# First stage of a decoder layer on eight cores: one product taken ahead of a normalisation, the last four tiles normalised together, narrow keys in one buffer row, last keys turned a product later

## The chip, the cores and the metric

The kernel runs as one program on the 8 cores of one Trainium2 chip. Each core owns 256 of the 2048 positions. It computes everything its own positions need, also the keys, values and recurrent state of the positions ahead of them, so no data passes between the cores. The metric is the time of the slowest core in microseconds (us); the time of a kernel is the median over its runs. Engines are named as in the profile: PE (TensorE, matmuls), PEld (its weight loads), DVE (VectorE), ACT (ScalarE), POOL (GpSimd), SP (the engine that only issues transfers here).

## The reference

One layer: normalise and modulate x, project it with one matrix, run three causal mixers, merge them, project again, add the residual and normalise. The first stage of the kernel computes the part cut out here.

```python
mod = (c @ w_mod[l] + b_mod[l])[:, None, :]
shift, scale, gate = jnp.split(mod.astype(jnp.float32), 3, axis=-1)
h = (_standardize(x) * (1.0 + scale) + shift).astype(dt)
proj = h @ w_in[l]
(q_a, k_a, v_a, z_a, q_b, f_b, i_b, z_b, ...) = jnp.split(proj, splits, axis=-1)
# HGRN2: f = lb + (1-lb) sigmoid(f_pre); k = 1 - f
# new_state = exp(b_end) * state + sum_s k_dec[s] v[s]
```

`k_a` and `v_a` are the keys and values of stick-breaking attention, `f_b` and `i_b` the forget gates and inputs of the recurrence; the first stage makes all four for every position and carries the recurrence's state up to the core's own positions.

## The kernel before

The program has three stages, each closed by a barrier of all engines: `prefix`, `mixers`, `attention_and_output`. The change touches `prefix` alone. Each fp32 matrix is held as a high and a low part, and each product is three passes of matmuls (`three_passes`, line 84).

**Products.** `prefix` runs 104 products in the order of the list `PRODUCTS`; the program speaks of product n. Products 0 to 19 are keys ("k", `N_KEYS` is 20): chunk c = n // 4 of the positions by block b = n % 4 of the columns. Chunks 0 to 2 hold 512 positions, chunks 3 and 4 hold 256 (narrow keys: products 12 to 19). Products 20 to 51 are values ("v"), one tile of 128 positions each. Then twice, for two pairs of heads: ten forget products ("f", 52 to 61 and 78 to 87; the first two of each ten belong to the core's own positions, the other eight are listed in `F_PRE`) and sixteen input products ("i", 62 to 77 and 88 to 103; the first two belong to the own positions). A product goes to one of four accumulators in PSUM, `acc[n % 4]`, so PE may begin product n only when product n - 4 has been taken out.

**Taking out.** ACT takes a product to the buffer `ev[n % 2]` (`take`, lines 513 for keys, 516 for values, 520 for forget gates, 522 for inputs), DVE makes the low part of keys and values (`take_low`, lines 696 and 699), and ACT issues the store to HBM (`store`, line 532 for keys, two transfers each; 535 values; 542 inputs). The instruction order of ACT is: take n, then store n - 1. An `ev` buffer has two rows of 512 numbers. A wide key fills both, high part in row 0 and low part in row 1, so take n waits until the store of n - 2, which used the same buffer, has landed. Narrow keys and values are `paired`: two products live in one `ev` buffer at a time, in two places, and take n waits for the store of n - 4. Before the change a narrow key's place is a half of the columns, across both rows; a value's place is one whole row. Hence `free_buffer` has a special wait for products 20 and 21, the first values behind keys: they wait for the stores of 18 and 19 as well.

**Normalising and turning.** x comes in tiles of 128 positions, loaded by SP. `LN_STEPS` groups them in six steps: step 3 is tiles 8 to 11 (chunk 2), step 4 tiles 12 and 13 (chunk 3), step 5 tiles 14 and 15 (chunk 4). In a step DVE makes the statistics (line 652), ACT the root (`roots`, line 445), DVE the inverse, and then each scales half of the tiles (`normalise`, line 451, on ACT). PE turns a chunk by 128 x 128 transposes (`turn_x`, line 345), eight column groups k, woven into products 7 (chunk 2), 11 (chunk 3) and 14 (chunk 4). ACT and DVE modulate each turned group out of one of four PSUM banks (`modulate`, lines 479, 482, 484; `low_part`, lines 684, 687), standing in their order ahead of products 6, 10 and 12; the fifth group of a chunk needs the first one's bank. The load of chunk 3's and 4's tiles is issued when chunk 2 is turned.

**State.** A forget product below the own positions goes from ACT over DVE (four operations) to POOL (`decay`, line 849), PE turns the result (`turn_keys`, line 354) two products later, and ACT takes it to `kT` (line 551). The input products are multiplied with `kT` by `add_state` (line 370), one product after their own. The weights of the next units are split on ACT, DVE and POOL (lines 70 and 76) after the last product that reads the old ones, and SP then loads the ones after (line 278).

Of the kernel before, what the change touches and what calls it, by code (L numbers as in the profile page):

```python
# [19 lines left out]
F32R = mybir.dt.float32r  # L20
# [5 lines left out]
P = 128  # L26
# [111 lines left out]
F_PRE = [n for n in range(NPROD) if PRODUCTS[n][0] == "f" and PRODUCTS[n][3] < NC - 1]  # L138
F_ALL = [n for n in range(NPROD) if PRODUCTS[n][0] == "f"]
I_PRE = [n for n in range(NPROD) if PRODUCTS[n][0] == "i" and PRODUCTS[n][3] < NTP]  # L140
DMAS = [{"k": 2, "v": 1, "f": int(c == NC - 1), "i": int(c >= NTP)}[kind] for kind, _, _, c in PRODUCTS]


# [5 lines left out]
def place(n):  # L149

    return n % 2 + 2 * (n // 2 % 2) if paired(n) else n % 2


def stored_by(n):

    return 16 * sum(DMAS[m] for m in range(n + 1) if place(m) == place(n))


def prefix(nc, sem, g, w, par, x, w_all, w_mod, scr):
    with ExitStack() as ctx:  # L160
# [71 lines left out]

            return min(4 * c + 4, 4 * LAST_PRE + 2 + 2 * (c - LAST_PRE)) if c >= LAST_PRE else 4 * c + 4

        def key_cols(n):
            width = CHUNKS[PRODUCTS[n][3]][1]
            at = width * (place(n) // 2)
            return slice(at, at + width)

        def x_tile(t):  # L240

# [86 lines left out]
        def _(pe):  # L328
# [89 lines left out]
            for n in range(WB + 2, NPROD):  # L418
                kind, u, b, c = PRODUCTS[n]
                products([n], (lambda k: [(TURN_IN[n], k)]) if n in TURN_IN else None)  # L420
                if n == GATE_END + 2:
                    residual_gate()

                if keys < len(F_PRE) and F_PRE[keys] <= n - 2:
                    turn_keys(keys)
                    keys += 1
                if states < len(I_PRE) and I_PRE[states] <= n - 1:
                    add_state(states)
                    states += 1
# [3 lines left out]
        def _(act):  # L433
# [39 lines left out]
            def modulate(c, k):  # L473
                m = KD * c + k
                if c == 0:
                    act.wait_ge(mod_ready, k + 1)
                act.wait_ge(turned, m + 1)
                if c < IN_PSUM:
                    nc.scalar.activation(turn_bank(m)[:], turn_bank(m)[:], ACT.Identity, scale=mod[:, 1, k:k + 1],
                                         bias=mod[:, 0, k:k + 1]).then_inc(y_done, 1)  # L480
                    act.wait_ge(y_done, m + 1)
                    nc.scalar.activation(h(0, c, k), turn_bank(m)[:], ACT.Copy).then_inc(h_hi_done, 1)
                else:
                    nc.scalar.activation(h(0, c, k), turn_bank(m)[:, 0:CHUNKS[c][1]], ACT.Identity, scale=mod[:, 1, k:k + 1],
                                         bias=mod[:, 0, k:k + 1]).then_inc(h_hi_done, 1)

            def free_buffer(n):

                pairs = n >= 4 and paired(n) and paired(n - 2)
                m = n - 4 if pairs else n - 2  # L490
                if pairs and PRODUCTS[n][0] != PRODUCTS[n - 2][0]:
                    act.wait_ge(stored[place(n - 2)], stored_by(n - 2))
                if n >= 4 and paired(n - 4) and not paired(n):
                    act.wait_ge(stored[place(n - 4)], stored_by(n - 4))
                if m < 0:
                    return
                if DMAS[m]:
                    act.wait_ge(stored[place(m)], stored_by(m))
                elif PRODUCTS[m][0] == "f":
                    act.wait_ge(kd_turned, F_PRE.index(m) + 1)  # L500
                else:
                    act.wait_ge(i_used, I_PRE.index(m) + 1)

            def take(n):
                kind, u, b, c = PRODUCTS[n]
                if n == N_KEYS:
                    act.wait_ge(rest_loaded, 32)
                act.wait_ge(acc_done, n + 1)
                free_buffer(n)
                e, a = ev[n % 2], acc[n % NACC]  # L510
                if kind == "k":
                    width = CHUNKS[c][1]
                    ins = nc.scalar.activation(e[:, 0, key_cols(n)].bitcast(F32R), a[:, 0:width], ACT.Copy)
                elif kind == "v":
                    out = e[:, place(n) // 2, :].rearrange("p (h l d) -> p h l d", h=4, l=2)[:, :, 0, :]
                    ins = nc.scalar.activation(out.bitcast(F32R), a[:, 0:UW].rearrange("p (h d) -> p h d", h=4), ACT.Copy,
                                               scale=mask[:, c:c + 1])
                elif kind == "f":
                    width = CHUNKS[c][1]
                    ins = nc.scalar.activation(e[:, 0, 0:width], a[:, 0:width], ACT.Sigmoid)  # L520
                else:
                    ins = nc.scalar.activation(e[:, 0, 0:UW], a[:, 0:UW], ACT.Copy, scale=mask[:, c:c + 1])
                ins.then_inc(taken, 1)

            def store(n):
                kind, u, b, c = PRODUCTS[n]
                e, s = ev[n % 2], stored[place(n)]
                if kind == "k":
                    act.wait_ge(low_taken, n + 1)
                    at, width = CHUNKS[c]  # L530
                    for part in range(2):
                        nc.scalar.dma_start(scr["k"][part, b * P:(b + 1) * P, at:at + width], e[:, part, key_cols(n)]).then_inc(s, 16)
                elif kind == "v":
                    act.wait_ge(low_taken, n + 1)
                    nc.scalar.dma_start(scr["v"][:, c, b * 512:(b + 1) * 512], e[:, place(n) // 2, :]).then_inc(s, 16)
                elif kind == "f" and c == NC - 1:
                    act.wait_ge(f_done, F_ALL.index(n) + 1)
                    hd = 2 * ((u - 4) // 2) + b
                    nc.scalar.dma_start(scr["f"][:, hd, :], e[:, 0, 0:OWN]).then_inc(s, 16)
                elif kind == "i" and c >= NTP:  # L540
                    act.wait_ge(taken, n + 1)
                    nc.scalar.dma_start(scr["i"][:, c - NTP, b * UW:(b + 1) * UW], e[:, 0, 0:UW]).then_inc(s, 16)
# [33 lines left out]
            for n in range(NPROD):  # L576
                kind, u, b, c = PRODUCTS[n]
                if n == 2:
                    for k in range(2, KD):
                        modulate(1, k)  # L580
                        if k in (2, 3):
                            store(k - 2)
                if n in MODULATE_AT:
                    store(n - 1)
                    for k in range(KD):
                        modulate(MODULATE_AT[n], k)
                if n == WB:
                    roots(3)
                    normalise(3)
                if n == N_KEYS + 2:  # L590
                    lower_bound()
                take(n)
                if n > 2 and n not in MODULATE_AT:
                    store(n - 1)
                if kind == "k" and b < 2 and c == LAST_PRE - 1:
                    roots(4 + b)
                    normalise(4 + b)
                for j in range(4, SPLIT_HERE):
                    if LAST_OF[A_PIECES[j][0] - 2] == n:
                        split(j)  # L600
                if keys < len(F_PRE) and F_PRE[keys] <= n - 2:
                    take_keys(keys)
                    keys += 1
            store(NPROD - 1)
# [4 lines left out]
        def _(dve):  # L609
# [80 lines left out]
            def take_low(n):  # L690
                kind, u, b, c = PRODUCTS[n]
                dve.wait_ge(taken, n + 1)
                e, a = ev[n % 2], acc[n % NACC]
                if kind == "k":
                    width = CHUNKS[c][1]
                    ins = nc.vector.tensor_tensor(e[:, 1, key_cols(n)], a[:, 0:width], e[:, 0, key_cols(n)], ALU.subtract)
                else:
                    parts = e[:, place(n) // 2, :].rearrange("p (h l d) -> p h l d", h=4, l=2)
                    ins = nc.vector.scalar_tensor_tensor(parts[:, :, 1, :], a[:, 0:UW].rearrange("p (h d) -> p h d", h=4),  # L699
                                                         mask[:, c:c + 1], parts[:, :, 0, :], ALU.mult, ALU.subtract)  # L700
                ins.then_inc(low_taken, 1)
# [63 lines left out]
            for n in range(NPROD):  # L765
# [13 lines left out]
                    for k in range(KD):  # L779
                        low_part(MODULATE_AT[n], k)  # L780
                if kind in "kv":
                    if kind == "k" and b < 2 and c == LAST_PRE - 1:
                        statistics(4 + b)
                        variance(4 + b)
                        invert(4 + b)
                    take_low(n)
                    i, r = divmod(n - GATE_AT, GATE_STEP)
                    if r == 0 and 0 <= i < KD:
# [1225 lines left out]
```

## Time and profile before

| | us |
|---|---|
| median of 3 runs | 804.72 |
| lowest, highest | 803.29, 805.97 |
| profiled execution, its own time | 802.96 |
| its span (slowest core, core 0) | 801.3 |
| fastest core in it | 791.1 |

The span runs from the first to the last instruction of the slowest core, here core 0. The profiled execution has one row per instruction; waits are inferred from semaphore events, and PE's busy time overlaps from one matmul to the next. Times in views are microseconds from the start of the core's span unless marked ns.

### The profile page before, as it was taken

The numbers are of one execution on the slowest core, as the hardware profiler recorded it, in microseconds if no ns is written. First come the engines' busy times: TensorE is split into PE (matmuls) and PEld (weight loads), VectorE is DVE, ScalarE is ACT, GpSimd is POOL, SyncE is SP. The second block draws the span as 40 slices with busy tenths as digits, with TensorE's granted clock in tenths as the row PEclk, the third lists the DMA queues.
The fourth block names the chain that finished last, engine by engine and source line by source line (L and its number), as shares of the span: only waits on it lengthen the run. The fifth ranks groups of instructions, "written<-read, shape, count | busy, mean of one in ns | idle before, by whom it ended". The sixth has DMA issues, their size and how long they took to land. (4 is left out here: it accounts for less than half of the span.)

```text
span 801.3 us, 13563 instructions; the slowest of 8 cores (791.1 to 801.3 us)
## 1 busy us (share of the span) xinstructions
PE 747.6 (93%) x5476; PEld 702.0 (88%) x5476; DVE 444.6 (55%) x636; ACT 334.5 (42%) x549; POOL 224.3 (28%) x231
## 2 busy tenths in 40 slices
PE   3769999899999999999999899998899999999995
PEld 2557779899999889998899899998899999999995
DVE  5787463143234330023400189959687987898587
ACT  5465644222112131121311232444587777777441
POOL 0000021202102120011300355401376767697120
PEclk9999999999999999999999999999999999999998
DMA  8993643664423010010010558494477595683572
GB/s 252 329 310 90 157 124 120 198 212 146 169 80 93 1 60 7 1 66 1 16 51 2 161 158 222 125 246 143 133 182 191 144 231 147 185 214 103 158 198 118
DMA packets 52720, 111.01 MB, mean 139 GB/s; under 512 B 4913, under 2 KB 26417, under 8 KB 51634
## 3 DMA queue, kind: packets, MB, share of 16 engines
q1 hardware_dynamic: 38832, 90.22, 39.4%
q10 hardware_dynamic: 13826, 19.93, 8.1%
q8 instruction: 43, 0.70, 0.4%
q14 instruction: 19, 0.16, 0.1%
HBM read 89.16 MB, written 18.87 MB: 135 GB/s over the span
## 5 line engine op out<-in xcount | busy, mean ns | idle before, releaser
L84 PE MATMUL a_acc<-w_hi,a_hp_hi 128*128 128x256 f32 x448 | 129.6, 289 | 2.7 <-DVE a_ev L699 2.7
L84 PE MATMUL a_acc<-w_lo,a_hp_hi 128*128 128x256 f32 x448 | 127.2, 284 | 0.0
L84 PE MATMUL a_acc<-w_hi,a_hp_lo 128*128 128x256 f32 x448 | 127.2, 284 | 0.0
L76 POOL TENSOR_TENSOR w_lo<-w_raw,w_hi 128x1024 fp32r<-128x1024 f32 x25 | 61.1, 2443 | 170.3 <-ACT w_hi L70 170.3
L84 PE MATMUL a_acc<-a_hp_hi,w_hi 128*128 128x512 f32 (+1 forms) x256 | 99.1, 387 | 6.8 <-DVE a_hp_lo L684 6.5
L84 PE MATMUL a_acc<-a_hp_lo,w_hi 128*128 128x512 f32 (+1 forms) x256 | 95.0, 371 | 0.0
L84 PE MATMUL a_acc<-a_hp_hi,w_lo 128*128 128x512 f32 (+1 forms) x256 | 95.0, 371 | 0.0
L84 PEld LDWEIGHTS a_acc<-w_hi,a_hp_hi 128*128 128x128 f32 x448 | 85.5, 191 | 3.1 <-DVE a_ev L699 3.1
L1911 POOL TENSOR_TENSOR c_hit<-c_hit,c_left 128x512 f32<-128x512 f32 (+1 forms) x64 | 75.3, 1179 | 43.8 <-DVE c_left L1780 42.3
L84 PEld LDWEIGHTS a_acc<-w_lo,a_hp_hi 128*128 128x128 f32 x448 | 85.3, 190 | 0.0
L84 PEld LDWEIGHTS a_acc<-w_hi,a_hp_lo 128*128 128x128 f32 x448 | 85.2, 190 | 0.0
L84 PE MATMUL b_acc<-ho_hi,w_hi 128*128 128x256 f32 (+1 forms) x256 | 75.0, 293 | 4.9 <-DVE w_lo L76 2.9
L70 ACT ACTIVATE w_hi<-w_raw 128x1024 fp32r<-128x1024 f32 x66 | 67.7, 1054 | 27.0 <-PE b_acc L84 13.9
L84 PE MATMUL b_acc<-ho_hi,w_lo 128*128 128x256 f32 (+1 forms) x256 | 73.8, 288 | 0.0
L84 PE MATMUL b_acc<-ho_lo,w_hi 128*128 128x256 f32 (+1 forms) x256 | 73.5, 287 | 0.0
L1780 DVE TENSOR_TENSOR_SCAN c_left<-c_z,c_left,c_hit 128x512 f32<-128x512 f32 x48 | 61.4, 1279 | 20.3 <-ACT c_z L1693 15.4
L76 DVE TENSOR_TENSOR w_lo<-w_raw,w_hi 128x1024 fp32r<-128x1024 f32 x41 | 62.1, 1524 | 17.4 <-ACT w_hi L70 17.0
L84 PEld LDWEIGHTS a_acc<-a_hp_hi,w_hi 128*128 128x128 f32 x256 | 48.9, 191 | 15.4 <-DVE a_hp_lo L684 6.5
L804 DVE COPY state<-a_st 128x128 f32<-128x128 f32 x4 | 1.0, 286 | 103.6 <-PE a_st L370 103.6
L84 PE MATMUL c_acc<-ho_hi,w_hi 128*128 128x256 f32 x192 | 54.4, 283 | 2.4 <-PEq L1957 2.4
L84 PEld LDWEIGHTS a_acc<-a_hp_hi,w_lo 128*128 128x128 f32 x256 | 48.9, 191 | 8.7
L84 PEld LDWEIGHTS a_acc<-a_hp_lo,w_hi 128*128 128x128 f32 x256 | 49.1, 192 | 6.9
(262 smaller groups left out, 1886.8 us busy)
## 6 DMA issues: line engine op xcount, KB each, us to landing
w_raw<-in_w_all SPq DMA_DIRECT2D x66, 512.0 KB, 5.5
a_wm<-in_w_mod SPq DMA_DIRECT2D x16, 512.0 KB, 17.5
values<-a_ev ACTq DMA_DIRECT2D x32, 256.0 KB, 2.3
b_raw<-in_w_all SPq DMA_DIRECT2D x16, 512.0 KB, 4.2
a_arena<-in_x SPq DMA_DIRECT2D x12, 512.0 KB, 8.1
keys<-a_ev ACTq DMA_DIRECT2D x24, 256.0 KB, 3.8
a_arena<-in_w_mod SPq DMA_DIRECT2D x8, 512.0 KB, 5.1
k_hl<-keys SPq DMA_DIRECT2D x8, 512.0 KB, 8.1
```

What stands on the lines that cost most here:

```text
L70: return nc.scalar.activation(w["hi"][unit % 2][:, cols], w["raw"][place][:], ACT.Copy)
L76: return engine.tensor_tensor(w["lo"][unit % 2][:, cols], w["raw"][place][:], w["hi"][unit % 2][:, cols].bitcast(F32), ALU.subtract)
L84: mm = nc.tensor.matmul(out, a, b, start=start and n == 0, stop=stop and n == 2)
L804: nc.vector.tensor_copy(state[:, 2 * b + hd, :], st_ps[hd][:, 0:P]).then_inc(state_done, 1)
L1780: nc.vector.tensor_tensor_scan(to[:, 0:width][:, ::-1], miss[:, 0:width][:, ::-1], hit[u % HITS][:, 0:width][:, ::-1], start, ALU.mult, AL ...
L1911: nc.gpsimd.tensor_tensor(hit[u % HITS][:, 0:width], hit[u % HITS][:, 0:width], to[:, 1:width + 1], ALU.mult).then_inc(a_done, 1)
```

## The change

Four edits, all in `prefix`.

1. ACT's program: at product 4, `take(4)` and `store(3)` now stand ahead of `roots(3)` and `normalise(3)`. 
2. Steps 4 and 5 of the normalisation, which stood at products 8 and 9, now both stand at product 8. On DVE they stand ahead of `take_low(8)`. On ACT they stood behind take 8 and take 9 and now stand ahead of take 8.
3. A narrow key keeps its high and low part side by side in one row of `ev`, the row that is its place. A value behind it uses the same rows, and the special wait for products 20 and 21 is gone.
4. The last of each eight turned key blocks (`F_PRE` index 7 and 15, products 61 and 87) is turned three products after its own and not two. ACT's `take_keys` moves along.

```diff
+def keys_due(i):
+
+    return F_PRE[i] + (3 if i % (2 * LAST_PRE + 2) == 2 * LAST_PRE + 1 else 2)
...
-        def key_cols(n):
-            width = CHUNKS[PRODUCTS[n][3]][1]
-            at = width * (place(n) // 2)
-            return slice(at, at + width)
+        def key_part(n, part):
+
+            if CHUNKS[PRODUCTS[n][3]][1] <= 256:
+                return ev[n % 2][:, place(n) // 2, part * 256:(part + 1) * 256]
+            return ev[n % 2][:, part, :]
...
-                if keys < len(F_PRE) and F_PRE[keys] <= n - 2:
+                if keys < len(F_PRE) and keys_due(keys) <= n:
                     turn_keys(keys)
...
-                if pairs and PRODUCTS[n][0] != PRODUCTS[n - 2][0]:
-                    act.wait_ge(stored[place(n - 2)], stored_by(n - 2))
...
+                if n == N_KEYS + 2:
+                    lower_bound()
+                if kind == "k" and b == 0 and c == LAST_PRE - 1:
+                    for s in (4, 5):
+                        roots(s)
+                        normalise(s)
+                take(n)
+                if n > 2 and n not in MODULATE_AT:
+                    store(n - 1)
                 if n == WB:
                     roots(3)
                     normalise(3)
-                if n == N_KEYS + 2:
-                    lower_bound()
-                take(n)
-                if n > 2 and n not in MODULATE_AT:
-                    store(n - 1)
-                if kind == "k" and b < 2 and c == LAST_PRE - 1:
-                    roots(4 + b)
-                    normalise(4 + b)
...
-                    if kind == "k" and b < 2 and c == LAST_PRE - 1:
-                        statistics(4 + b)
-                        variance(4 + b)
-                        invert(4 + b)
+                    if kind == "k" and b == 0 and c == LAST_PRE - 1:
+                        for s in (4, 5):
+                            statistics(s)
+                            variance(s)
+                            invert(s)
                     take_low(n)
```

The uses of `key_cols` in take, `take_low` and store became `key_part`; ACT's call of `take_keys` has the same new condition as PE's `turn_keys`.

ACT around product 4, before. The names: `a_ev` is the buffer `ev`, `a_acc` an accumulator, `a_ve` and `a_std` the variance and its root, `a_arena` holds x's tiles, `a_low_taken` counts `take_low`, `a_stored0` the stores that free a place.

```order
L532 DMA keys<-a_ev0 128x512 [waits a_low_taken]
L532 DMA keys<-a_ev0 128x512
L445 ACTIVATE a_std<-a_ve 128x4 [waits a_ve_done]
L451 ACTIVATE a_arena<-a_arena,a_shift,a_rstd 128x1024 [waits a_shift_done]
L451 ACTIVATE a_arena<-a_arena,a_shift,a_rstd 128x1024
L513 ACTIVATE a_ev0<-a_acc0 128x512 [waits a_stored0,a_acc_done]
L532 DMA keys<-a_ev1 128x512 [waits a_low_taken]
L532 DMA keys<-a_ev1 128x512
L513 ACTIVATE a_ev1<-a_acc1 128x512 [waits a_stored1,a_acc_done]
```

The same place after the change:

```order
L538 DMA keys<-a_ev0 128x512 [waits a_low_taken]
L538 DMA keys<-a_ev0 128x512
L519 ACTIVATE a_ev0<-a_acc0 128x512 [waits a_stored0,a_acc_done]
L538 DMA keys<-a_ev1 128x512 [waits a_low_taken]
L538 DMA keys<-a_ev1 128x512
L453 ACTIVATE a_std<-a_ve 128x4 [waits a_ve_done]
L459 ACTIVATE a_arena<-a_arena,a_shift,a_rstd 128x1024 [waits a_shift_done]
L459 ACTIVATE a_arena<-a_arena,a_shift,a_rstd 128x1024
L519 ACTIVATE a_ev1<-a_acc1 128x512 [waits a_stored1,a_acc_done]
```

Take 4 and the two transfers of store 3 moved from behind the root and the two scaled tiles to ahead of them.

ACT around products 8 and 9, before (the first row is take 8):

```order
L513 ACTIVATE a_ev0<-a_acc0 128x512 [waits a_stored0,a_acc_done]
L532 DMA keys<-a_ev1 128x512 [waits a_low_taken]
L532 DMA keys<-a_ev1 128x512
L445 ACTIVATE a_std<-a_ve 128x2 [waits a_ve_done]
L451 ACTIVATE a_arena<-a_arena,a_shift,a_rstd 128x1024 [waits a_shift_done]
L513 ACTIVATE a_ev1<-a_acc1 128x512 [waits a_stored1,a_acc_done]
L532 DMA keys<-a_ev0 128x512 [waits a_low_taken]
L532 DMA keys<-a_ev0 128x512
L445 ACTIVATE a_std<-a_ve 128x2 [waits a_ve_done]
L451 ACTIVATE a_arena<-a_arena,a_shift,a_rstd 128x1024 [waits a_shift_done]
L532 DMA keys<-a_ev1 128x512 [waits a_low_taken]
```

And after, from the first root to store 9:

```order
L453 ACTIVATE a_std<-a_ve 128x2 [waits a_ve_done]
L459 ACTIVATE a_arena<-a_arena,a_shift,a_rstd 128x1024 [waits a_shift_done]
L453 ACTIVATE a_std<-a_ve 128x2 [waits a_ve_done]
L459 ACTIVATE a_arena<-a_arena,a_shift,a_rstd 128x1024 [waits a_shift_done]
L519 ACTIVATE a_ev0<-a_acc0 128x512 [waits a_stored0,a_acc_done]
L538 DMA keys<-a_ev1 128x512 [waits a_low_taken]
L538 DMA keys<-a_ev1 128x512
L519 ACTIVATE a_ev1<-a_acc1 128x512 [waits a_stored1,a_acc_done]
L538 DMA keys<-a_ev0 128x512 [waits a_low_taken]
L538 DMA keys<-a_ev0 128x512
L538 DMA keys<-a_ev1 128x512 [waits a_low_taken]
```

Both roots and both scaled tiles moved ahead of take 8, and nothing stands between the takes and their stores.

PE behind product 89 (63 in the first pair of heads), before. `a_tp1` is the bank of the turned keys, `a_st0` and `a_st1` hold the state; each accumulator's rows stand for a product of 24 matmuls.

```order
L84 MATMUL a_acc1<-w_hi1,ho_lo 128x256
L354 MATMUL a_tp1<-ident,a_ev1 128x128 [waits a_kT_done,a_kd_done]
L354 MATMUL a_tp1<-ident,a_ev1 128x128 x3
L84 MATMUL a_acc2<-w_hi1,a_hp3_hi 128x256 [waits a_taken]
...
L84 MATMUL a_acc3<-w_hi1,a_hp3_hi 128x256 [waits a_taken]
...
L370 MATMUL a_st0<-a_ev0,a_arena 128x128 [waits a_state_done,a_kT_done,a_taken]
L370 MATMUL a_st1<-a_ev0,a_arena 128x128
```

And after:

```order
L84 MATMUL a_acc1<-w_hi1,ho_lo 128x256
L84 MATMUL a_acc2<-w_hi1,a_hp3_hi 128x256 [waits a_taken]
...
L362 MATMUL a_tp1<-ident,a_ev1 128x128 [waits a_kT_done,a_kd_done]
L362 MATMUL a_tp1<-ident,a_ev1 128x128 x3
L84 MATMUL a_acc3<-w_hi1,a_hp3_hi 128x256 [waits a_taken]
...
L378 MATMUL a_st0<-a_ev0,a_arena 128x128 [waits a_state_done,a_kT_done,a_taken]
L378 MATMUL a_st1<-a_ev0,a_arena 128x128
```

The turn moved behind product 90 (64 in the first pair), so one product and not two stands between the turn and the first state product.

## Rows read from the trace of the kernel before

**Rows 1.** Page of the kernel before: head, and part 1's row of TensorE.

```profile
span 801.3 us, 13563 instructions; the slowest of 8 cores (791.1 to 801.3 us)
...
PE 747.6 (93%) x5476; PEld 702.0 (88%) x5476; DVE 444.6 (55%) x636; ACT 334.5 (42%) x549; POOL 224.3 (28%) x231
```

**Rows 2.** Span of core 7: span, mean granted TensorE clock.

```profile
core 7: 799.2 us, clock 0.991
```

**Rows 3.** Waits of TensorE on core 0, 60 to 490 us: total, times, longest.

```profile
PE a_acc L84 <- DVE a_ev L699: 2.7, 2, 2.6
PE a_st L370 <- ACT a_ev L522: 2.3, 1, 2.3
PE a_tp L354 <- POOL a_ev L849: 2.2, 2, 1.1
```

**Rows 4.** The same view, core 7, 60 to 490 us.

```profile
PE a_acc L84 <- DVE a_ev L699: 3.2, 2, 1.8
```

**Rows 5.** Timeline of ACT, core 0: start, duration, instruction, count, [idle before, releaser].

```profile
71.73 1.95 ACTq L532 DMA_DIRECT2D keys<-a_ev  x2
78.15 0.20 ACT L445 ACTIVATE a_std<-a_ve 128x4 f32<-128x4 f32 x1 [6.80 <-DVE a_ve L664]
...
78.89 0.81 ACTq L532 DMA_DIRECT2D keys<-a_ev  x2
...
81.08 0.57 ACT L513 ACTIVATE a_ev<-a_acc 128x512 fp32r<-128x512 f32 x1
83.50 0.60 ACT L513 ACTIVATE a_ev<-a_acc 128x512 fp32r<-128x512 f32 x1 [1.84 <-DMA keys<-a_ev]
```

**Rows 6.** Timeline of TensorE, core 0, around the turns of chunks 2 and 3.

```profile
81.39 0.60 PE L345 MATMUL a_tp<-ident,a_arena 128*128 128x128 f32 x4
...
82.53 0.60 PE L345 MATMUL a_tp<-ident,a_arena 128*128 128x128 f32 x4
...
87.89 0.66 PE L345 MATMUL a_tp<-ident,a_arena 128*128 128x128 f32 x4 [1.80 <-DVE a_hp_lo L684]
...
89.16 0.66 PE L345 MATMUL a_tp<-ident,a_arena 128*128 128x128 f32 x4
...
114.83 0.44 PE L345 MATMUL a_tp<-ident,a_arena 128*128 128x128 f32 x2 [1.37 <-DVE state L687]
```

**Rows 7.** Timeline of ACT, core 0, products 6 to 9.

```profile
97.35 0.82 ACTq L532 DMA_DIRECT2D keys<-a_ev  x2
104.64 0.60 ACT L513 ACTIVATE a_ev<-a_acc 128x512 fp32r<-128x512 f32 x1 [7.66 <-DMA keys<-a_ev]
...
110.00 0.60 ACT L513 ACTIVATE a_ev<-a_acc 128x512 fp32r<-128x512 f32 x1 [2.60 <-DMA keys<-a_ev]
...
112.84 0.81 ACTq L532 DMA_DIRECT2D keys<-a_ev  x2
```

**Rows 8.** Timeline of DVE, core 0, first statistics of chunk 3.

```profile
98.37 1.29 DVE L652 BATCH_NORM_STATS2 a_stats<-a_arena 128x6 f32<-128x512 f32 x2 [0.45 <-DMA a_arena<-in_x]
```

**Rows 9.** Timeline of ACT, core 0, around products 20 and 21.

```profile
150.28 1.06 ACT L70 ACTIVATE w_hi<-w_raw 128x1024 fp32r<-128x1024 f32 x1 [0.62 <-DMA w_raw<-in_w_all]
...
159.51 0.47 ACT L516 ACTIVATE a_ev<-a_acc,mask 128x256 fp32r<-128x256 f32 x1 [5.26 <-DMA keys<-a_ev]
```

**Rows 10.** Timeline of TensorE, core 0, last key turn and first state product.

```profile
293.75 0.66 PE L354 MATMUL a_tp<-ident,a_ev 128*128 128x128 f32 x4 [1.09 <-POOL a_ev L849]
...
302.39 1.22 PE L370 MATMUL a_st<-a_ev,a_arena 128*128 128x128 f32 x4 [2.28 <-ACT a_ev L522]
```

**Rows 11.** Timeline of ACT, core 0, the same stretch.

```profile
294.53 0.33 ACTq L542 DMA_DIRECT2D inputs<-a_ev  x1
...
301.87 0.47 ACT L522 ACTIVATE a_ev<-a_acc,mask 128x256 f32<-128x256 f32 x1 [6.36 <-DMA inputs<-a_ev]
```

**Rows 12.** Loads of weights (line 278), core 0, 292 to 305 us.

```profile
DMA to landing us min/median/max: 5.9/6.3/6.7
```

**Rows 13.** Windows, core 0: stretch, length, busy of PE, PEld, DVE, ACT, POOL, PEclk, DMA share, GB/s.

```profile
302.00:305.50 3.50, 3.11 (x14) 3.11 (x15) 0.00 (x0) 0.81 (x2) 0.00 (x0) 0.52 0.11 37
```

More of the change, by code:

```diff
@@ L512, in take @@
                     width = CHUNKS[c][1]
-                    ins = nc.scalar.activation(e[:, 0, key_cols(n)].bitcast(F32R), a[:, 0:width], ACT.Copy)
+                    ins = nc.scalar.activation(key_part(n, 0).bitcast(F32R), a[:, 0:width], ACT.Copy)
                 elif kind == "v":
@@ L531, in store @@
                     for part in range(2):
-                        nc.scalar.dma_start(scr["k"][part, b * P:(b + 1) * P, at:at + width], e[:, part, key_cols(n)]).then_inc(s, 16)
+                        nc.scalar.dma_start(scr["k"][part, b * P:(b + 1) * P, at:at + width], key_part(n, part)).then_inc(s, 16)
                 elif kind == "v":
@@ L600, in _ @@
                         split(j)
-                if keys < len(F_PRE) and F_PRE[keys] <= n - 2:
+                if keys < len(F_PRE) and keys_due(keys) <= n:
                     take_keys(keys)
@@ L695, in take_low @@
                     width = CHUNKS[c][1]
-                    ins = nc.vector.tensor_tensor(e[:, 1, key_cols(n)], a[:, 0:width], e[:, 0, key_cols(n)], ALU.subtract)
+                    ins = nc.vector.tensor_tensor(key_part(n, 1), a[:, 0:width], key_part(n, 0), ALU.subtract)
                 else:
```

## The prediction

> **What bounds the kernel now.** First the page: PE is busy for 93% of the span, so a microsecond is won only where PE waits or works slowly [rows 1]. The change touches the first stage alone, so the second view is PE's waits in that stage. Core 0, which sets the span, waits 2.7 us for values being taken out and 2.2 us, twice 1.1, for POOL before a turn of keys [rows 3]. The timeline of PE shows the rest: 1.80 us in the turning of chunk 2, 1.37 us in that of chunk 3 [rows 6], and 2.28 us before the first state product [rows 10]. The stage ends at a barrier and PE is its last engine, so I count what PE gains before the barrier as won in full, if it is still won when PE arrives there. The reader should see in each row not the wait alone but what is late next once it goes.
>
> **Product 4 ahead of step 3.** Before, ACT idles 6.80 us until the variance comes, at 78.15 us, then scales two tiles and takes product 4 at 81.08, though that product was complete a whole product earlier: PE has product 6 behind it too when it begins to turn chunk 2, at 81.39 [rows 6]. Store 3 is issued at 78.89, and take 5, which needs its buffer, starts at 83.50 [rows 5]. So a store here takes 4.6 us. Afterwards take 4 waits only for store 2, issued from 71.73 on: landed by 71.73 + 4.6 + 0.4 for its second transfer = 76.7. Take 4 (0.6 us) ends at 77.3, before the root at 78.15, so the normalisation is not delayed. That cover is 0.9 us. Store 3 lands at 76.7 + 4.6 = 81.3, take 5 begins there and not at 83.50, and ACT's first modulation of chunk 2, which stands behind take 5 and its store, comes 2.2 us earlier. PE then finds the bank free: the 1.80 us go, and so does the drag behind it, where turns come every 1.27 us (87.89 to 89.16) and not every 1.14 (81.39 to 82.53, with nothing late) [rows 6]: 4 x 0.13 = 0.5. The sum, 2.3, is capped by the 2.2 that ACT moves. **PE stands 2.2 us earlier when product 8 begins.**
>
> **Steps 4 and 5 together.** This decides whether the 2.2 us survive until chunk 3 is turned, in product 11, where PE already waits 1.37 us [rows 6]. Before: store 6 is issued at 97.35 and take 8 waits for it until 104.64; store 7 follows, take 9 waits for that until 110.00, DVE makes step 5's statistics ahead of the low part of 9, and store 9 comes at 112.84 [rows 7]. From there to PE's release at 114.83 are 2.0 us [rows 6]. After: everything up to the tile's arrival moves 2.2 earlier, since the load is issued when chunk 2 is turned. DVE's first statistics go from 98.37, where it waits for x [rows 8], to 96.2. Two tiles by 1.5 us and 0.6 of waiting for the second tile (an estimate from 1.29 for the two halves of one tile and 0.45 of waiting for the first [rows 8]) give 99.8; variance, root and inverse about 0.9 (root at 78.15 to the scaling that runs when store 3 is issued at 78.89 [rows 5]); DVE's own scaling 0.8; two more tiles 3.0; variance, root and inverse again 0.8: ACT scales its last tile at 105.3. Take 8 begins at 106.5, 1.9 later than the 104.64 of before [rows 7]. What is queued behind it is store 7. But store 3 was issued at 78.89 [rows 5], while the two scalings were still running: ACT's issuing part runs ahead of its arithmetic. So store 7 goes out at about 105.4. With 3.7 to 5.3 us to land (4.6 in [rows 5]; take 8 to take 9 is 5.4 in [rows 7]; 3.7 is my estimate for a store with no load of x beside it) take 9 starts at 109.1 to 110.7. Nothing now stands before the low part of 9, so store 9 follows 1.3 later, at 110.4 to 112.0: 0.8 to 2.4 earlier than 112.84. PE is released as much earlier. **I take 1.9 of gain here, with ends 0 and 2.5**; 0 is the case in which store 7 is issued only behind take 8. This replaces the 2.2 and is not added to it. PE's wait in chunk 3 stays, at about 1.7 us.
>
> **Narrow keys in one row.** Take 21 waits 5.26 us for store 19 and starts at 159.51 [rows 9]; PE loses 2.7 in two waits, the longer 2.6 [rows 3], before products 24 and 25, which need the accumulators of 20 and 21. Without the special wait take 20 comes behind the split that starts at 150.28 and lasts 1.06 [rows 9], at 151.4, take 21 at about 152. What is late next is take 22, which waits for store 18. Before, take 20 waited for that store and ended at 159.51 - 5.26 = 154.25, so it lands by 153.8; product 26, which needs take 22, begins two products, some 5.7 us, behind 24. The number of instructions, transfers and their lengths (256 columns) stays. **Gain 2.7.** Core 7 loses 3.2 at the same place [rows 4].
>
> **Last keys later.** PE waits 1.09 us for POOL at 293.75 [rows 10] and as much once more [rows 3]. A product of 256 columns takes about 2.85 us (the two between the turn's end near 294.4 and 300.11, where the next wait begins [rows 10]). So POOL's work is hidden and both waits go. But ACT stands behind this turn: take 63 needs the buffer that the turn frees, store 62 is issued behind take 63 (294.53), take 64 waits for that store (301.87, after 6.36 us) [rows 11], and PE's first state product waits for take 64 [rows 10]. Turn, take and issue come 1.8 us later now (2.85 - 1.09), and PE comes 1.1 earlier. Where does the store land? Two loads of weights were issued just before it, at 292.8, and landed 5.9 and 6.7 us later, the last near 299.9 [rows 12]; the store landed behind them. If they hold it back, it lands where it did. Then in the first pair nothing is won on core 0: the wait of 2.28 becomes 3.4. In the second pair the state product waited for nothing (the 2.3 of the first pair is the only wait for ACT's inputs in [rows 3]); I take 0.3 of new wait, an estimate between 0 and the 1.1 that the turn brings: gain 0.8. **Sum for both pairs 0.8**, ends -2.8 and +2.2. The low end is a store that lands 1.8 later because it was issued 1.8 later, in both pairs (-1.8 and -1.0). I stay near the middle because the loads are nearly through when the store is issued. The Trainium skill, page "DMA: Bandwidth & Descriptors", section "Queues, rings and completion order", says that each DMA engine takes turns between the rows of rings it has work for. By that rule the store need not stand behind the loads, its landing follows its issue, and the sum would be the low end.
>
> **Sum.** 1.9 + 2.7 + 0.8 = 5.4 us on core 0: span 801.3 to 795.9. The profiled execution took 802.96 against a median of 804.72, so it stands 1.8 below; 804.72 - 5.4 = **799.3 us**. Is core 0 still the slowest? Core 7 is 2.1 us below it [rows 1, 2] and gives up 3.2 for the values alone [rows 4], so it ends at 796.0 or less: core 0, or a tie.
>
> **Rivals.** (a) *Take 8 eats the head start.* Store 7 is issued behind take 8, at 106.5, take 9 comes at 111 or later, and chunk 3 is turned no earlier than before. Against it speaks 78.89 in [rows 5]. Gain 2.7 + 0.8 = 3.5: 801.2. (b) *The last keys cost more than they bring*, the low end above: 1.9 + 2.7 - 2.8 = 1.8: 802.9. For it: the store's 6.4 us of waiting [rows 11]; against it: the loads end at 299.9 [rows 12]. (c) *Core 0's lag is an accident.* After its wait of 2.28 us the granted clock was 0.52 for 3.5 us [rows 13], which is the lower of the two levels (1.2 GHz), and cost some 1.7 us. If neither that wait nor the slow stretch comes again, 3.6 us more go: 795.7. For it: it happens once, not in both pairs [rows 3]; against: the store still ends behind two loads. (d) *Slower: take 4 holds the normalisation.* Take 4 now stands ahead of the root and waits for store 2. If that store lands later than 77.5 us, 5.8 us after 71.73, root, scaled tiles and the turning of chunk 2 slip one for one, since PE reached that turn at 81.39 [rows 6], when ACT's scaling had ended only 0.3 before (81.08) [rows 5]. It decides from 5.8 us, eats the other gains at about 9.5 and at 12 gives some 807. Against it: the store before and after took 4.6 [rows 5].
>
> **Numbers.** Forecast (797.5 to 801) 0.56; (c) 0.16; (a) 0.13; (b) 0.11; (d) 0.04. A measurement of this kernel can tell about 0.3%, 2.4 us, from no change. Faster than 802.3 are the forecast, (c) and (a): 0.85. Within 0.3%: (b), 0.11. Slower: (d), 0.04. The range takes in (c) nearly whole and (b): 795.3 to 803.0.
>
> **What would show it.** The changed profile should have no wait of PE for values at product 24 or 25; no wait of PE for the high and low part of chunk 2; a wait of 1 to 2.5 us at chunk 3 on core 0 (more than 3.5 means rival a); ACT's take 8 ahead of 107 with store 7's issue before it; no wait of PE for POOL, but a short one for ACT before the first state product in each pair (above 2 us in the second: rival b). The stage's barrier should come 5 us earlier, and what follows it should be as long as before. I would be wrong altogether if a later stage gave the time back, or if the slowest core lost time in the opening 60 us, which the change does not touch.

## The result, and the profile after

| | before | after |
|---|---|---|
| median (us) | 806.61 | 802.51 |
| lowest to highest | 801.36 to 868.39 | 796.19 to 808.51 |
| runs | 21 | 21 |
| profiled execution, span of its slowest core | 801.3 (core 0) | 802.3 (core 5) |

The ratio of the changed kernel to the one before is 0.9942, with a 95% interval of 0.9922 to 0.9962. That is 4.7 us of 806.6 (3.1 to 6.3); the medians differ by 4.1. The ratio leaves out executions in which one die was slowed down. The two profiled executions do not show the gain: their spans are 801.3 and 802.3. One execution is one draw, since the slowest of eight cores sets it, and the cores of this very execution lie between 790.3 and 802.3. The two draws are unlike as well: the one of before took 802.96, which is 3.65 below its median, and the changed one took 804.05, which is 1.5 above. So the waits have to be read one by one, and on more than one core.

First the page of the changed kernel, the row of TensorE that answers to [rows 1].

```profile
PE 749.2 (93%) x5476; PEld 702.8 (88%) x5476; DVE 445.6 (56%) x636; ACT 334.4 (42%) x549; POOL 224.4 (28%) x231
```

Then PE's waits in the changed kernel on its slowest core, core 5, 60 to 490 us: waiting line, releaser, total, times, longest. It answers to [rows 3]. Lines 353, 362 and 378 are the old 345, 354 and 370 (turn x, turn keys, state product).

```profile
PE a_st L378 <- ACT a_ev L528: 3.9, 2, 3.2
PE a_tp L353 <- DVE state L694: 2.2, 1, 2.2
PE b_acc L84 <- PEq L1965: 2.0, 1, 2.0
PE a_tp L353 <- DVE a_ev L703: 1.9, 2, 1.3
PE a_tp L353 <- DVE a_hp_lo L691: 1.6, 1, 1.6
```

And the same view, 60 to 449 us, of core 0 of the same execution, which ended at 790.8.

```profile
PE a_st L378 <- ACT a_ev L528: 1.5, 2, 1.3
PE a_tp L353 <- DVE a_ev L703: 0.6, 1, 0.6
```

Two waits of before are missing on both cores: that for values (2.7 in [rows 3]) and that for POOL (2.2). In the first place PE now does not wait at all. In the second it waits for ACT before the first state product of each pair, 3.9 us in all on core 5 and 1.5 on core 0. The turning waits (line 353, chunks 2 and 3) are gone on core 0 and all there on core 5; the 0.6 left on core 0, and 0.6 of the 1.9 on core 5, belong to chunk 1. The 2.0 on core 5 is the first matmul behind the stage's barrier.

That matmul begins at 443.2 us in the mean of the eight cores before and at 442.6 after, and from there to the end it is 353.4 and 353.2 us. So nothing behind the stage changed, and in this one pair of executions the stage itself is only 0.6 shorter, not 5.

ACT on core 5 at products 3 to 5, timeline with start, duration, instruction and idle time before it, answers to [rows 5]. Line 519 takes keys out, 538 stores them, 453 is the root, 459 scales a tile.

```profile
73.18 1.39 ACTq L538 DMA_DIRECT2D keys<-a_ev  x2
79.24 0.60 ACT L519 ACTIVATE a_ev<-a_acc 128x512 fp32r<-128x512 f32 x1 [5.50 <-DMA keys<-a_ev]
79.27 0.81 ACTq L538 DMA_DIRECT2D keys<-a_ev  x2
80.33 0.20 ACT L453 ACTIVATE a_std<-a_ve 128x4 f32<-128x4 f32 x1 [0.49 <-DVE a_ve L671]
80.98 2.37 ACT L459 ACTIVATE a_arena<-a_arena,a_shift,a_rstd 128x1024 f32<-128x1024 f32 x2 [0.44 <-DVE a_shift L679]
85.43 0.60 ACT L519 ACTIVATE a_ev<-a_acc 128x512 fp32r<-128x512 f32 x1 [2.08 <-DMA keys<-a_ev]
```

Store 2 is issued at 73.18 and take 4 waits for it until 79.24. That is 6.1 us. Take 4 has ended at 79.84, and ACT then idles 0.49 more: the root at 80.33 waits for DVE's variance, not for take 4. The scaled tiles end at 83.35. Take 5 waits for store 3, issued at 79.27, until 85.43, which is 6.2 us. On core 0 of the same execution:

```profile
76.11 0.60 ACT L519 ACTIVATE a_ev<-a_acc 128x512 fp32r<-128x512 f32 x1 [4.71 <-DMA keys<-a_ev]
78.19 0.20 ACT L453 ACTIVATE a_std<-a_ve 128x4 f32<-128x4 f32 x1 [1.48 <-DVE a_ve L671]
...
81.12 0.57 ACT L519 ACTIVATE a_ev<-a_acc 128x512 fp32r<-128x512 f32 x1
```

Here take 4 is over 1.5 us before the root can start, and take 5 follows the scaling without a wait, as the prediction had it. Why is the variance later on core 5? DVE makes the statistics of step 3 (line 659) behind the low part of product 3 (line 703), and that needs take 3. First core 5, then core 0:

```profile
73.78 0.69 DVE L703 TENSOR_TENSOR a_ev<-a_acc,a_ev 128x512 f32<-128x512 f32 x1 [1.51 <-ACT a_ev L519]
74.39 1.28 DVE L659 BATCH_NORM_STATS2 a_stats<-a_arena 128x6 f32<-128x512 f32 x2
```

```profile
72.26 1.28 DVE L659 BATCH_NORM_STATS2 a_stats<-a_arena 128x6 f32<-128x512 f32 x2
```

On core 5 take 3 waited 1.71 us for store 1, until 73.15, and everything behind it came later. The edit does not touch that wait. PE's timeline on core 5 shows the price, answering to [rows 6]: 1.31 us at the first turn of chunk 2, where nothing was waited for on core 0 before (81.39 in [rows 6]), and 1.64 at its fifth, for which take 5 was late.

```profile
83.45 0.63 PE L353 MATMUL a_tp<-ident,a_arena 128*128 128x128 f32 x4 [1.31 <-DVE a_ev L703]
89.83 0.66 PE L353 MATMUL a_tp<-ident,a_arena 128*128 128x128 f32 x4 [1.64 <-DVE a_hp_lo L691]
```

ACT on core 5 at products 6 to 9, answering to [rows 7]:

```profile
99.30 0.81 ACTq L538 DMA_DIRECT2D keys<-a_ev  x2
...
108.75 0.81 ACTq L538 DMA_DIRECT2D keys<-a_ev  x2
109.44 0.57 ACT L519 ACTIVATE a_ev<-a_acc 128x512 fp32r<-128x512 f32 x1
114.26 0.60 ACT L519 ACTIVATE a_ev<-a_acc 128x512 fp32r<-128x512 f32 x1 [4.24 <-DMA keys<-a_ev]
```

And on core 0:

```profile
103.70 0.81 ACTq L538 DMA_DIRECT2D keys<-a_ev  x2
104.76 0.57 ACT L519 ACTIVATE a_ev<-a_acc 128x512 fp32r<-128x512 f32 x1
107.35 0.60 ACT L519 ACTIVATE a_ev<-a_acc 128x512 fp32r<-128x512 f32 x1 [2.02 <-DMA keys<-a_ev]
```

On both cores store 7 is issued ahead of take 8, though it stands behind it in the program. From its issue to take 9 it is 5.5 us on core 5 and 3.65 on core 0.

The values, again core 5, answering to [rows 9]. Line 522 takes values out.

```profile
154.09 1.06 ACT L70 ACTIVATE w_hi<-w_raw 128x1024 fp32r<-128x1024 f32 x1 [3.58 <-DMA w_raw<-in_w_all]
155.05 0.82 ACT L522 ACTIVATE a_ev<-a_acc,mask 128x256 fp32r<-128x256 f32 x2
...
161.86 0.47 ACT L522 ACTIVATE a_ev<-a_acc,mask 128x256 fp32r<-128x256 f32 x1 [3.52 <-DMA keys<-a_ev]
```

Takes 20 and 21 run one behind the other right after the split. The wait for a keys' store has moved to take 23 (161.86), and PE does not feel it.

Last the state product on core 5, answering to [rows 10, 11, 13]. PE:

```profile
301.55 1.23 PE L378 MATMUL a_st<-a_ev,a_arena 128*128 128x128 f32 x4 [3.22 <-ACT a_ev L528]
```

ACT, where line 528 takes an input product and 548 stores it:

```profile
295.58 0.47 ACT L528 ACTIVATE a_ev<-a_acc,mask 128x256 f32<-128x256 f32 x1 [5.17 <-PE a_tp L362]
295.61 0.33 ACTq L548 DMA_DIRECT2D inputs<-a_ev  x1
301.02 0.47 ACT L528 ACTIVATE a_ev<-a_acc,mask 128x256 f32<-128x256 f32 x1 [4.97 <-DMA inputs<-a_ev]
```

And the windows ahead of this wait's end and behind it: stretch, length, busy time of PE, PEld, DVE, ACT and POOL, granted clock, share of the DMA engines, GB/s.

```profile
292.00:300.50 8.50, 6.32 (x54) 6.12 (x52) 0.28 (x1) 0.47 (x1) 1.23 (x1) 1.00 0.43 141
300.50:307.50 7.00, 5.95 (x28) 5.95 (x29) 0.00 (x0) 1.47 (x3) 0.00 (x0) 0.51 0.05 19
```

Store 62 takes 5.4 us from its issue to take 64. PE waits 3.22 us, and then the granted clock is 0.51 for 7 us, its lower level of 1.2 GHz: some 3.4 us more.

### The profile page after: what moved, and what is told of

The parts are those of the page before. It is cut to its first block and busy times, and to the rows that moved or that the text cites. A ratio compares the mean times of both kernels' runs of the same rounds, so it can differ in the third digit from the quotient of the medians.

```text
span 802.3 us, 13562 instructions; the slowest of 8 cores (790.3 to 802.3 us)
## 1 busy us (share of the span) xinstructions
PE 749.2 (93%) x5476; PEld 702.8 (88%) x5476; DVE 445.6 (56%) x636; ACT 334.4 (42%) x549; POOL 224.4 (28%) x231
```

## The experiments

Four runs, each with one of the four edits alone and the rest of the kernel as before. Each was timed against the kernel before in 3 rounds on the same chip, and profiled once. The theory under test is the prediction's own account: 1.9 us for edits 1 and 2 together, 2.7 for the narrow keys, 0.8 for the last keys. Its rival is that the stores decide what edits 1, 2 and 4 bring. The profiled executions of edits 1, 2 and 3 are among the slower ones of their ten (807.35, 805.39 and 805.64 against medians of 804.23, 802.52 and 799.82), so their waits are rather longer than usual.

**Edit 1 alone.**

```diff
-                if n == WB:
-                    roots(3)
-                    normalise(3)
                 take(n)
                 if n > 2 and n not in MODULATE_AT:
                     store(n - 1)
+                if n == WB:
+                    roots(3)
+                    normalise(3)
```

> Edit 1 alone (product 4 taken ahead of step 3 of the normalisation), all else as before. Theory A (the prediction's term): PE's wait in the turning of chunk 2 (0.8 to 1.8 us per core before) goes on all cores, and the wait of chunk 3 grows by what was won, where it was there. Theory B (the head start depends on how fast stores 2 and 3 land): the wait of chunk 2 goes only on cores where take 4 begins within about 5 us of store 2's issue; where it begins later, ACT's root waits for take 4 and PE waits up to 1.3 us at the first turn of chunk 2 instead, so that the mean over eight cores gains under 1 us. Values wait 1 to 3 us as before, keys of the last turn 1.1 us twice as before. Time: A 2 us faster, B within 1 us of before.

Ratio 0.9974, interval 0.9938 to 1.001. PE's waits in the turning (line 353) on core 0 and on core 4 of the profiled execution, 60 to 448 us:

```profile
PE a_tp L353 <- DVE a_ev L704: 0.6, 1, 0.6
```

```profile
PE a_tp L353 <- DVE a_ev L704: 2.2, 2, 1.6
...
PE a_tp L353 <- DVE a_hp_lo L692: 1.9, 1, 1.9
```

On core 0 no wait of chunk 2 is left (the 0.6 belongs to chunk 1 and is in every kernel). On core 4 it is 1.6 at the first turn and 1.9 at the fifth. So it went both ways in one execution: four cores have none, cores 4 and 5 have 3.5 us each, and cores 2 and 3 under 1. On cores 4 and 5 store 2 needed 6.2 us, on core 0 3.8. That the stores decide is theory B. Two of its details were wrong. Its bound of about 5 us between store 2's issue and take 4 was too low: cores 1 and 7 needed 5.2 and 5.1 us and had no wait. And the wait at the first turn does not need take 4: in the run of edit 2, where take 4 stands behind the scaling as before, core 0 shows it too, behind a take 3 that waited for its store. ACT and PE there:

```profile
70.88 0.60 ACT L521 ACTIVATE a_ev<-a_acc 128x512 fp32r<-128x512 f32 x1 [1.95 <-DMA keys<-a_ev]
```

```profile
81.18 0.63 PE L353 MATMUL a_tp<-ident,a_arena 128*128 128x128 f32 x4 [1.56 <-issue]
```

In all six executions twelve cores have a take 3 that waited for store 1 (0.65 to 2.0 us), and all twelve wait 0.25 to 1.6 us at the first turn; only two others do, cores 3 and 6 of the changed kernel with 0.3.

**Edit 2 alone.**

```diff
+                if kind == "k" and b == 0 and c == LAST_PRE - 1:
+                    for s in (4, 5):
+                        roots(s)
+                        normalise(s)
                 take(n)
...
-                if kind == "k" and b < 2 and c == LAST_PRE - 1:
-                    roots(4 + b)
-                    normalise(4 + b)
```

(and DVE's statistics in the same way)

> Edit 2 alone (the last four tiles normalised together at product 8). Theory A: without the head start of edit 1, ACT's take 8 moves about 2 us later, but take 9 and store 9 come no later than before, and PE's wait in the turning of chunk 3 (0 to 2.1 us before) shrinks by 1 to 2 us. Theory B: what ends last is the landing of stores 6 and 7 behind the loads of x, which this edit does not move: take 9 starts where it did or up to 1 us later and the wait of chunk 3 stays at 0 to 2.5 us. Time: A up to 1 us faster, B within 1 us of before.

Ratio 0.9969, interval 0.993 to 1.0007. The wait in the turning of chunk 3 has a mean over the cores of 1.24 us, between 0 and 3.2; before it was 0.81. PE's wait there on the slowest core, core 1:

```profile
PE a_tp L353 <- DVE state L696: 2.5, 1, 2.5
```

The waits of this execution fit theory B: the wait of chunk 3 did not shrink. It is gone on cores 2, 4 and 6, where take 9 came 3.6 us behind the issue of store 7, and there on the other five, where that took 5.0 to 6.0. That the ratio came out at 0.997 cannot be read as a gain, since its interval holds 1; the mean over the cores, further down, leaves it open.

**Edit 3 alone.**

```diff
+            if CHUNKS[PRODUCTS[n][3]][1] <= 256:
+                return ev[n % 2][:, place(n) // 2, part * 256:(part + 1) * 256]
+            return ev[n % 2][:, part, :]
...
-                if pairs and PRODUCTS[n][0] != PRODUCTS[n - 2][0]:
-                    act.wait_ge(stored[place(n - 2)], stored_by(n - 2))
```

> Edit 3 alone (narrow keys in one buffer row, the special wait before products 20 and 21 gone). Expected by the prediction: PE's waits for values at products 24 and 25 (mean 1.9 us over the cores before, up to 3.8) and the slow-clock stretches behind them are gone on all cores, nothing else changes; 2 to 3 us faster. Rival: the wait moves to products 26 and 27 (takes 22 and 23 now wait for stores 18 and 19); then it shows there as a wait for DVE of 1 us or more and the time is as before.

Ratio 0.9938, interval 0.9906 to 0.9969: 5.0 us of 805.5 (2.5 to 7.6), about the same as the whole change. The 2 to 3 us expected lie at the low end of that. PE's waits on its slowest core, core 1, 60 to 449 us:

```profile
PE a_tp L353 <- DVE state L693: 4.0, 1, 4.0
PE a_tp L353 <- DVE a_hp_lo L690: 2.7, 1, 2.7
PE a_tp L362 <- POOL a_ev L855: 2.2, 2, 1.1
```

No core has a wait for values left, at products 24 and 25 or later. The rival (it moves to 26 and 27) falls. The slowest core of this execution also shows what an unlucky core loses in the two turnings: 6.7 us.

**Edit 4 alone.**

```diff
+    return F_PRE[i] + (3 if i % (2 * LAST_PRE + 2) == 2 * LAST_PRE + 1 else 2)
...
-                if keys < len(F_PRE) and F_PRE[keys] <= n - 2:
+                if keys < len(F_PRE) and keys_due(keys) <= n:
```

> Edit 4 alone (the last keys of each pair turned a product later). Theory A (store held by the weight loads before it): the wait for POOL (1.1 us twice) goes, PE waits for ACT before the first state product by 0.5 to 1 us more than before; net 0.5 to 1 us won per core. Theory B (as the changed kernel's trace shows): the first pair's new wait is 1.3 us or more, so that pair gives nothing or loses 0.2 us, the second pair's is 0.2 to 0.6 and gains 0.6; net within 0.5 us of 0.4 us faster. Waits for values and in the turning of chunks 2 and 3 as before.

Ratio 1.0018, interval 0.9966 to 1.0071, so nothing that can be told from no change. PE's wait before the state products on the slowest core, core 6:

```profile
PE a_st L378 <- ACT a_ev L530: 4.0, 2, 2.0
```

The 2.2 us for POOL are gone on all cores, and 0.9 to 4.7 us of waiting for ACT stand in their place. The mean over the cores is 1.6 in the first pair and 0.9 in the second. In this execution the edit takes 2.2 us away and adds 2.3 (2.5, less the 0.2 that these waits come to in the mean of the executions without the edit). Theory B, and on cores 0, 4 and 6 worse than it: their second pair waits 2.0 to 2.1. The ratio is the least certain of the four, as it rests on four executions.

**All six executions together.** Every run has one profiled execution of eight cores. The mean wait of PE per core, in us, from the timelines:

| | turning chunk 2 | turning chunk 3 | values | POOL | state, first pair | state, second pair |
|---|---|---|---|---|---|---|
| before | 1.14 | 0.81 | 1.91 | 2.17 | 0.39 | 0.11 |
| changed | 1.46 | 1.70 | 0 | 0 | 1.85 | 0.31 |
| edit 1 | 1.08 | 1.16 | 1.87 | 2.17 | 0 | 0 |
| edit 2 | 2.28 | 1.24 | 1.07 | 2.17 | 0.12 | 0 |
| edit 3 | 1.40 | 1.54 | 0 | 2.17 | 0.08 | 0.08 |
| edit 4 | 2.65 | 1.56 | 3.08 | 0 | 1.61 | 0.89 |

Waits that an edit does not touch differ from row to row by up to 1.5 us in the mean, because the stores and the loads of x land at other times. So a column is compared over all rows with and without the edit. With edit 1 the wait of chunk 2 is 1.27 (two executions), without it 1.87 (four): 0.6 less. With edit 2 that of chunk 3 is 1.47 (two), without it 1.27 (four): 0.2 more. Neither difference can be told from the spread of the rows (1.14 to 2.65 and 0.81 to 1.56 without the edit). For edits 3 and 4 the columns are clear in each row.

**Every execution, not only the profiled one.** The spans of the eight cores are on record for each execution, and their mean moves less from one execution to the next than the slowest does. The mean span over the executions that the ratios keep, and its standard error:

| | executions | mean span (us) | less than before |
|---|---|---|---|
| before | 27 | 797.5 ± 0.3 | |
| edit 1 | 9 | 796.0 ± 0.4 | 1.5 |
| edit 2 | 9 | 795.3 ± 0.5 | 2.2 |
| edit 3 | 10 | 793.8 ± 0.3 | 3.7 |
| edit 4 | 4 | 798.7 ± 1.0 | -1.2 |

Edit 3 stands out here as well. But edits 1 and 2 alone also come out 1.5 and 2.2 us lower on the average core, about three standard errors of the difference or more. Their profiled executions do not show where, so the traces are too few to call these two edits worthless. The whole change is not in the table, as it was timed at another time and the spans of the kernel before are not on record for that one.

**Not tried.** Two kernels that would have settled more were not run. The first is the changed kernel with the two weight loads ahead of stores 62 and 88 held back until the stores have landed; the second is edits 1 to 3 with POOL's last decay ahead of its weight split in place of edit 4. No run holds two or three of the edits, so how they add up is open too. So that the loads hold the store back rests on the traces below, not on a run that moved them.

## Why the prediction was right, and where a step was off

The time is 4.7 us lower by the ratio, 4.1 by the medians; forecast were 5.4. The forecast median of 799.3 is 3.2 below the measured 802.51; that median of before was itself 806.61 over 21 runs, not 804.72. Taken as a time, 802.51 is nearest to rival (b)'s 802.9; taken as a difference, 3.1 to 6.3 holds the forecast and rival (a)'s 3.5, and not the 1.8 of (b) nor the 9.0 of (c). The range and the sign held. That the sum came so near was in part luck: the point estimates are 5.0 for the term of 2.7, and all four edits together bring no more than that one alone. By its own steps:

1. **Narrow keys, 2.7: right in its mechanism, and perhaps too low.** The wait is gone on all eight cores in both executions that have the edit. Alone it is 2.5 to 7.6 us faster, and 3.7 on the average core. Why that is more than the mean wait of 1.9 is not shown; on cores 1 and 7 of before the lower clock followed these waits, and the slow stretches went with them. The next in line was take 22; in fact take 23 waits (161.86 on core 5), and neither reaches PE. Over the eight cores of before this wait had a mean of 1.9 and a largest value of 3.8, so the 2.7 is core 0's.

2. **Product 4, 2.2 at product 8: mis-sized.** The step that failed is "So a store here takes 4.6 us". Store 2 took 3.6 to 6.3 us from issue to landing. The wait of chunk 2 is gone on six of the sixteen cores that have the edit, and on none of the 32 that have not. On those six store 2 took 3.8 to 5.2 us (core 0: 4.3), take 5 found store 3 landed, and it went as written. On the other ten take 5 still waited for store 3, 5.2 to 6.3 us behind its issue, where the prediction had 4.6. Rival (d), take 4 holding the root, shows only on cores 3 and 6 of the changed kernel: there take 4 came 6.1 us behind the issue, the root stood right behind it, and the first turn lost 0.3 us. The 1.31 us at core 5's first turn are not rival (d), since ACT waited for the variance there; they come from store 1, which held take 3. PE's mean wait in chunk 2 is 0.6 lower with the edit than without, not 2.2, and even the 0.6 is uncertain.

3. **Steps 4 and 5, 1.9 in place of the 2.2: the mechanism held, the size depends on the core.** Store 7 goes out ahead of take 8, which speaks against rival (a), and nothing stands between take 9 and store 9. On core 0 it went better than forecast: store 7 at 103.70 (forecast 105.4), take 9 at 107.35 (109.1 to 110.7), and no wait in chunk 3, where some 1.7 us were expected to stay. The step that was off is "With 3.7 to 5.3 us to land". On five of the sixteen cores with the edit take 9 came 3.6 us behind store 7's issue, and on just these five the wait of chunk 3 is gone. On the other eleven it came 5.0 to 6.1 us behind, and they wait 1.3 to 3.2 us. In the four executions without edit 2 the mean wait of chunk 3 is 1.27, with it 1.47. So the traces show no gain, while the mean span of edit 2 alone does; what it is worth stays open.

4. **Last keys, 0.8: right in the second pair, too high in the first.** In the changed kernel's execution the second pair goes from 1.09 + 0.11 to 0.31: 0.9 won, where 0.8 were forecast. The first pair goes from 1.09 + 0.39 to 1.85, which is 0.4 lost where 0 was forecast. On cores 3 and 5 that pair did what rival (b) warned of: 3.2 us of waiting, and the lower clock behind it (0.54 and 0.51). The step that failed is "If they hold it back, it lands where it did". The store did land behind the loads, but in the first pair 1.3 to 1.7 us behind the last of them, and before the change 0.3 to 0.4 behind on seven of eight cores. Why 1 us more, the traces do not tell. Core 0 was the eighth: before, its store landed 1.9 us behind loads that took up to 6.7 us, and after, 1.3 us behind loads that took up to 5.0. So its wait went from 2.28 to 1.27 and not to the 3.4 of the prediction, which is luck of the loads. In edit 4's own run the second pair waits 0.9 in the mean, so its 0.9 of gain is not safe either.

5. **Rival (c), that core 0's lag is an accident**, is true as far as it goes: in the changed kernel's execution core 0 is among the two fastest (790.8) and core 5 the slowest. It was no gain, because another core has the bad luck each time. The slowest of eight is lifted by whichever core has late stores. The step of the prediction that this refutes is its look at core 7 alone ("core 0, or a tie"): in the changed kernel's execution cores 3, 5 and 7 end at 799.7, 802.3 and 798.0, all above the 796 at which the prediction saw the slowest.

So the gain that is shown, in the time and in the traces, is edit 3: alone 0.9938, all four 0.9942. Edits 1 and 2 alone seem to bring 1.5 and 2.2 us on the average core, and edit 4 nothing that can be told. Yet all four together are no faster than edit 3 alone. Whether that is noise, with intervals of 0.4% and less, or one edit taking back what another gives, no run tells.

## What to carry to other kernels

A wait on a buffer that is free but for the way two kinds of data lie in it is the best thing to remove: it goes on every core, whatever the transfers do. Where a step is moved ahead of another, what counts is not the usual landing time of the store that it waits for but the longest on any core, since everything queued behind it now has that wait. When one instruction comes late, read its own releaser before blaming what was moved ahead of it: here the row of the root named the variance. On a metric of the slowest of eight cores, compare each wait over all cores of several executions before a term is written down from one core's row, and compare the mean span of the cores too, which is steadier than the slowest.

## What the runs showed of the hardware

**In the second pair the store landed just behind the loads ahead of it, however late it was issued.** In the second pair the two weight loads of core 5, changed kernel, 395 to 408 us, and the store that was issued 2.9 us after the second of them at 398.87:

```profile
L286 SPq DMA_DIRECT2D w_raw<-in_w_all x2: 328/378/428, 398.5 to 398.9; - x2
...
DMA to landing us min/median/max: 4.4/4.9/5.3
```

```profile
L548 ACTq DMA_DIRECT2D inputs<-a_ev x1: 326/326/326, 401.8 to 401.8; - x1
...
DMA to landing us min/median/max: 2.7/2.7/2.7
```

Before the change on core 0 the store was issued 1.4 us after the second load, the first lines of the same two views being loads at 398.1 and 398.5 and a store at 399.8:

```profile
DMA to landing us min/median/max: 4.2/4.6/5.1
```

```profile
DMA to landing us min/median/max: 4.1/4.1/4.1
```

The last load landed at 404.2 and 403.6, the store at 404.5 and 403.9: 0.33 us behind in both, though its own time was 2.7 in the one and 4.05 in the other. The same 0.3 to 0.4 us holds on all eight cores in the second pair of both executions. It is no rule for every place: in the first pair of the changed kernel it was 1.3 to 1.7 us. By the rule cited in the prediction (engines take turns between queues) it need not be so. The same section of the Trainium skill, "Queues, rings and completion order" in "DMA: Bandwidth & Descriptors", also says that a transfer's semaphore write lands only after every earlier write of that DMA engine, whatever the queue. The 0.33 us of the trace fit that, and the 1.3 to 1.7 us do not speak against it, but no run here moved the loads to test it.

**The same store of keys took 3.6 to 6.3 us** at the same place of the program, store 2, over the 48 cores of six executions, with some neighbouring cores alike (4 and 5 at 6.2 in the run of edit 1, 0 at 3.8).

**The lower clock does not follow from the length of PE's wait alone.** On core 5 a wait of 3.22 us was followed by 7 us at 0.51; on core 0 before, one of 2.28 by 3.5 us at 0.52 [rows 10, 13]; the waits of 1.3 to 1.6 us in the state product on the other cores of the changed kernel by none. Nor does the longer wait always do it: on the same core 0 the 2.6 us before the values [rows 3] left the granted clock at 1.00 from 154 to 170 us, while the 2.28 us did not.
